# Gate vectors of a decoder layer: a selection by f32 matmuls, or a spread by DMA through rows in DRAM

**Profiler page.** How to read it: one execution, slowest core, us unless ns; L and a number is a source line. 1 busy time by engine, 2 the same in 40 slices (tenths; PEclk the granted TensorE clock), 3 DMA queues, 4 the chain that set the end, 5 groups by cost and what they waited for, 6 DMA issues and landing times.

```text
span 885.6 us, 18899 instructions; the slowest of 8 cores (881.1 to 885.6 us)
## 1 busy us (share of the span) xinstructions
PE 805.1 (91%) x6867; PEld 552.2 (62%) x6966; DVE 368.8 (42%) x705; ACT 312.7 (35%) x800; POOL 238.5 (27%) x266
## 2 busy tenths in 40 slices
PE   0379979899979999999999999999999999999995
PEld 0334556577757777686666666666666666666663
DVE  0224725546464665562334253252532534425231
ACT  2245343436563554543223232232322322223121
POOL 2300336547665646642011020020200202002021
PEclk9999999999999999999999999999999999999998
DMA  8999512856422886599932002030020200201010
GB/s 191 168 183 172 100 52 72 186 196 121 97 58 74 208 156 134 143 157 189 176 81 95 1 26 72 1 96 1 5 91 1 95 2 1 95 1 48 1 47 25
DMA packets 16976, 80.19 MB, mean 91 GB/s; under 512 B 2020, under 2 KB 2804, under 8 KB 12152
## 3 DMA queue, kind: packets, MB, share of 16 engines
q0 software_dynamic: 5616, 39.36, 26.7%
q1 hardware_dynamic: 11272, 39.64, 13.6%
HBM read 96.65 MB, written 20.12 MB: 132 GB/s over the span
## 4 chain that ended last, share of the span: by engine, by line
PE 87%; DMA 4%; issue 2%; DVE 2%; ACT 2%; POOL 1%; SPq 0%; POOLq 0%; DVEq 0%; ACTq 0%
PE pb L546 55%; PE pb L741 26%; DMA wmix<-w_in_vg 2%; DMA wg_sb<-w_gate_up 2%; PE pb L592 1%; PE pb L633 1%; PE pb L575 1%; PE pb L656 0%; PE pb L702 0%; PE pb L669 0%; PE pb L671 0%; ACT late L972 0%; DVE hT L1215 0%; DVE late L1313 0%; PE pb L684 0%
## 5 line engine op out<-in xcount | busy, mean ns | idle before, releaser
L546 PE MATMUL pb<-h2T,wmix 128*128 128x256 bf16 (+3 forms) x1285 | 157.0, 280 | 6.7 <-DMA wmix<-w_in_vg 6.4
L1609 POOL TENSOR_TENSOR xr<-xr,tmpG 128x512 f32<-128x512 f32 x34 | 42.1, 1269 | 397.2 <-DVE tmpG L1373 397.2
L546 PEld LDWEIGHTS pb<-h2T,wmix 128*128 128x128 bf16 (+1 forms) x1288 | 120.6, 98 | 42.3 <-issue 9.3
L546 PE MATMUL pb<-h2T,wpre 128*128 128x256 bf16 (+1 forms) x1152 | 124.7, 267 | 0.0
L1013 ACT ACTIVATE er<-pb 128x512 f32<-128x512 f32 x68 | 40.7, 598 | 227.1 <-PE pb L546 227.1
L546 PEld LDWEIGHTS pb<-h2T,wpre 128*128 128x128 bf16 x1152 | 107.5, 98 | 18.5
L546 PE MATMUL pb<-hT,wmix 128*128 128x128 bf16 (+1 forms) x1768 | 111.5, 224 | 4.8 <-POOL hT L1507 2.8
L546 PEld LDWEIGHTS pb<-hT,wmix 128*128 128x128 bf16 (+1 forms) x1768 | 104.4, 100 | 9.0 <-issue 6.1
L1013 ACT ACTIVATE u_p<-pb 128x512 f32<-128x512 f32 x68 | 40.6, 598 | 81.6 <-PE pb L546 81.6
L1363 DVE SCALAR_TENSOR_TENSOR hT<-pb,er 128x512 bf16<-128x512 f32 x28 | 19.3, 691 | 90.0 <-ACT er L1013 90.0
L1554 POOL TENSOR_TENSOR xr<-xr,tmpG 128x512 f32<-128x512 f32 x30 | 37.8, 1266 | 70.0 <-DVE tmpG L1287 70.0
(11 more groups left out here) (202 smaller groups left out, 1149.4 us busy)
## 6 DMA issues: line engine op xcount, KB each, us to landing
wpre<-w_ada POOLq DMA_DIRECT2D x12, 1024.0 KB, 15.9
xr<-x_spill SPq DMA_DIRECT2D x17, 512.0 KB, 3.3
yp<-xr SPq DMA_DIRECT2D x16, 512.0 KB, 2.7
x_spill<-xr SPq DMA_DIRECT2D x15, 512.0 KB, 4.8
xr<-xp SPq DMA_DIRECT2D x11, 512.0 KB, 4.4
wpre<-w_up POOLq DMA_DIRECT2D x4, 1024.0 KB, 11.0
wmix<-w_up POOLq DMA_DIRECT2D x4, 1024.0 KB, 20.7
wmix<-w_down POOLq DMA_DIRECT2D x4, 1024.0 KB, 20.0
```

Of the source, the lines that this page charges most:

```text
L546: m = pe.matmul(out, lhsT=lhsT(kc), rhs=rhs(kc), start=(kc == 0), stop=(kc == nk - 1))
L1609: pool.tensor_tensor(out=x[:, half * 512:(half + 1) * 512], in0=x[:, half * 512:(half + 1) * 512], in1=tmpG[:, half * 512:(half + 1) * 512 ...
```

**Timings so far.**

| | us |
|---|---|
| median of 3 runs | 888.48 |
| all runs | 887.67, 888.48, 962.55 |
| the profiled execution's own time | 887.16 |
| its span on the slowest core | 885.6 |
| TensorE busy (share of the span) | 805.1 (91%) |
| VectorE busy | 368.8 (42%) |
| ScalarE busy | 312.7 (35%) |
| GpSimd busy | 238.5 (27%) |
| TensorE's share of the chain that ended last | 87% |
| of it the `sel` matmuls, line 575 | 0.7% |

**Task.**

```python
mod = (jax.nn.silu(c) @ w_ada + b_ada)[:, None, :]        # c: (sequences, 1024)
sh1, sc1, g1, sh2, sc2, g2 = jnp.split(mod, N_MOD, axis=-1)
h = rmsnorm(x, norm1_g) * (1 + sc1) + sh1
m, gla_new, conv_new = mixer(h, gla_state, conv_state, ...)
x = x + g1 * m
h = rmsnorm(x, norm2_g) * (1 + sc2) + sh2
f = jnp.square(jax.nn.relu(h @ w_up)) @ w_down
x = x + g2 * f
```

**Change tried.** The selection matmuls and ScalarE's copies are left out. The bias is added in the product `mod` itself: a ninth matmul with one contraction row (a row of 17 ones and the bias row, both f32, at partition 32) joins the eight bf16 ones in PSUM. VectorE copies the 17 rows to `modc` as before; SyncE stores them to an internal DRAM tensor and loads them from there into `G_p` with a step of zero over 128 partitions, and into `G_s` with each row repeated 8 times. The readers of `G` wait for these loads. The diff, without the list entries of ScalarE's and the banks' order, and the semaphores' declaration:

```diff
@@ -52,11 +52,7 @@
     s = np.arange(128)[:, None]
     t = np.arange(128)[None, :]
     cf[:, C_ID:C_ID + 128] = (s == t)
-    cf[0, C_EP:C_EP + 128] = 1.0
-    cf[17, C_EP:C_EP + 128] = 1.0
-    cf[17, C_ES:C_ES + 128] = 1.0
-    for q in range(16):
-        cf[1 + q, C_ES + 8 * q:C_ES + 8 * q + 8] = 1.0
+    cf[32, C_EP:C_EP + 17] = 1.0
     cf[:, C_SMT:C_SMT + 16] = (np.arange(128)[:, None] // 8 == np.arange(16)[None, :])
     cb = np.zeros((128, NCB), np.float32)
     cb[:, CB_ID:CB_ID + 128] = (s == t)
...
@@ -171,8 +163,6 @@
             yield "att", 3
             yield "oT", 2
             yield "bB", 3
-            yield "sel", (4, 0)
-            yield "sel", (4, 1)
             yield "C", k
         yield "o", k - 1
         if k == SPOS + 1:
@@ -182,9 +172,6 @@
             yield "kv", k - 1
         if mid is not None:
             yield "out", mid
-        if k == NB:
-            yield "sel", (5, 0)
-            yield "sel", (5, 1)
         if k == LAST:
             yield "T", NT
         yield "r", k
@@ -223,8 +210,6 @@
             yield "up", u
             for n in norms_in(u):
                 yield "T", n
-        if u in SEL_IN:
-            yield "sel", SEL_IN[u]
         yield "down", u - LAG
 
 
...
@@ -329,6 +311,7 @@
     convp = dout("convp", [128, 8])
     glas = dout("glas", [128, 4096])
     convs = dout("convs", [128, 128])
+    gates_d = nc.dram_tensor("gate_rows", [17, 2 * D], F32, kind="Internal").ap()
     x1d = nc.dram_tensor("x1_spill", [NT * 128, D], F32, kind="Internal").ap()
 
     U = bank_uses()
@@ -370,7 +353,7 @@
         wc = cst_f[:, C_WC:C_WC + 12].rearrange("p (j c) -> p j c", j=3)
         modT = sb("modT", [128, 4, 8, 17])
         G = [sb("G_p", [128, D]), sb("G_s", [128, D])]
-        modc = [sb(f"modc{i}", [18, 512]) for i in range(2)]
+        modc = [sb(f"modc{i}", [33, 512]) for i in range(2)]
         scT = sb("scT", [128, 8, 17], BF16)
         fgv = sb("fgv", [128, D])
         v_bf = [fgv[:, 256 * i:256 * (i + 1)].bitcast(BF16) for i in range(2)]
...
@@ -565,14 +549,10 @@
                             group(b, pb[b][:, h * 32:h * 32 + 17], lambda kc: a[:, kc, h * 128:(h + 1) * 128],
                                   lambda kc: scT[:, kc, :], 8, h == 3)
                     else:
-                        group(b, pb[b][0:17, 0:512], lambda kc: scT[:, kc, :], lambda kc: a[:, kc, :], 8)
-                elif what == "sel":
-                    j, g = i
-                    b = take(("sel", i))
-                    emptied(("mod", j))
-                    pe.wait_ge(in_brow, 64 if j >= 10 else 32)
-                    esel = cst_f[0:18, C_EP:C_EP + 128] if g == 0 else cst_f[0:18, C_ES:C_ES + 128]
-                    pe.matmul(pb[b][:, :], lhsT=esel, rhs=modc[j % 2][:, :], start=True, stop=True).then_inc(full[b], 1)
+
+                        pe.wait_ge(in_brow, 64 if i >= 10 else 32)
+                        group(b, pb[b][0:17, 0:512], lambda kc: scT[:, kc, :] if kc < 8 else cst_f[32:33, C_EP:C_EP + 17],
+                              lambda kc: a[:, kc, :] if kc < 8 else modc[i % 2][32:33, :], 9)
                 elif what == "bT":
 
                     pe.wait_ge(in_cst, CONSTS_IN)
...
@@ -845,14 +819,6 @@
                     act.activation(out=ct_e, in_=ct_e, func=AF.Ln, bias=1.0).then_inc(c_exp, 1)
                     act.wait_ge(c_exp, 2)
                     act.activation(out=ct_e, in_=ct_e, func=AF.Exp, scale=-1.0).then_inc(c_sig, 1)
-                elif what == "sel":
-                    j, g = i
-                    filled(("sel", i))
-                    b = U["sel", i][0]
-                    if j == 10 and g == 0:
-                        emptied(("out", LAST, 0))
-                        emptied(("out", LAST, 1))
-                    act.activation(out=G[g][:, (j % 2) * 512:(j % 2 + 1) * 512], in_=pb[b][:, :], func=AF.Copy).then_inc(free[b], 1)
                 elif what == "sg_cast":
                     act.wait_ge(in_sg, 16)
                     for g in range(4):
@@ -1178,7 +1144,7 @@
                                           in1=V(cst_f[:, C_BA + 4 * i:C_BA + 4 * i + 1], [[1, 4], [0, 17]]), op=ALU.add).then_inc(free[b], 1)
                     else:
                         if i >= 10:
-                            filled(("sel", (i - 6, 1)))
+                            dve.wait_ge(out_g[i % 2], 16)
                         dve.tensor_copy(out=modc[i % 2][0:17, :], in_=pb[b][0:17, 0:512]).then_inc(free[b], 1)
                 elif what == "modpost":
                     slot, last = (0, 1) if i == 0 else (2, 7)
@@ -1283,7 +1249,7 @@
                             filled(("kvs", 7))
                         take_tmp(half)
                         tmp_read[half] = (x1_added, 2 * i + 1 + half)
-                        emptied(("sel", (5, 1)))
+                        dve.wait_ge(in_g, 64)
                         dve.tensor_tensor(out=tmpG[:, half * 512:(half + 1) * 512], in0=pb[b][:, :],
                                           in1=G[0 if i != SPOS else 1][:, half * 512:(half + 1) * 512], op=ALU.mult).then_inc(free[b], 1)
                 elif what == "att":
@@ -1363,7 +1329,7 @@
                         dve.scalar_tensor_tensor(out=aT[i % 5][:, f * 512:(f + 1) * 512], in0=pb[b][:, :], scalar=0.0,
                                                  in1=rl[(n - 1) % 2], op0=ALU.max, op1=ALU.mult).then_inc(free[b], 1)
                 elif what == "evac":
-                    emptied(("sel", (11, 1)))
+                    dve.wait_ge(in_g, 128)
                     for t, j in enumerate(block_tiles(i)):
                         for half in range(2):
                             b = U["down", i, t, half][0]
@@ -1637,8 +1603,26 @@
                 sp.wait_ge(x1_added, 2 * (j + 1))
                 sp.dma_start(out=x1d[j * 128:(j + 1) * 128, :], in_=xr[x_slot(j)]).then_inc(out_x[x_slot(j)], 16)
 
+            def store_gate(j):
+
+                emptied(("mod", j))
+                c0 = (j // 6) * D + (j % 2) * 512
+                sp.dma_start(out=gates_d[:, c0:c0 + 512], in_=modc[j % 2][0:17, :]).then_inc(out_g[j % 2], 16)
+
+            def load_gate(j):
+                sp.wait_ge(out_g[j % 2], 16 * (j // 6 + 1))
+                c0 = (j // 6) * D + (j % 2) * 512
+                hs = slice((j % 2) * 512, (j % 2 + 1) * 512)
+                prompt = bass.AP(gates_d.tensor, gates_d.offset + c0, [[0, 128], [1, 512]])
+                sample = bass.AP(gates_d.tensor, gates_d.offset + 2 * D + c0, [[2 * D, 16], [0, 8], [1, 512]])
+                sp.dma_start(out=G[0][:, hs], in_=prompt).then_inc(in_g, 16)
+                if j == 4:
+
+                    filled(("att", NB - 1))
+                sp.dma_start(out=G[1][:, hs], in_=sample).then_inc(in_g, 16)
+
             def load_brow(j):
-                sp.dma_start(out=modc[j % 2][17:18, :], in_=b_row[:, j * 512:(j + 1) * 512]).then_inc(in_brow, 16)
+                sp.dma_start(out=modc[j % 2][32:33, :], in_=b_row[:, j * 512:(j + 1) * 512]).then_inc(in_brow, 16)
 
             sp.dma_start(out=ct_sb, in_=cT).then_inc(in_cT, 16)
             for n in range(2):
@@ -1652,7 +1636,9 @@
             load_x(6)
             sp.dma_start(out=u_s0, in_=sconv).then_inc(in_us, 16)
             for j in (4, 5):
-                filled(("sel", (j, 1)))
+                store_gate(j)
+            for j in (4, 5):
+                load_gate(j)
                 load_brow(j + 6)
             for k in range(5, NT + 1):
                 for j in late_outs(k) if k < NT else (LAST - 1,):
@@ -1680,6 +1666,11 @@
                     sp.wait_ge(out_cp, 16)
                     sp.dma_start(out=fg_row, in_=bass.AP(fing.tensor, fing.offset, [[0, 128], [1, D]])).then_inc(in_fg, 16)
             store_x1(LAST)
+
+            for j in (10, 11):
+                store_gate(j)
+            for j in (10, 11):
+                load_gate(j)
             load_x(LAST + 5)
             for j in range(NT):
                 n = NT + j
```

More of the change, by code:

```diff
@@ L77, in block_tiles @@
     return [j for j in (2 * b, 2 * b + 1) if j < NT]
-SEL_IN = {5: (10, 0), 6: (10, 1), 7: (11, 0), 8: (11, 1)}
 def evac_after(u):
@@ L260, in bank_uses @@
     for what, i in pe_order():
-        if what in ("bgz", "bgu", "bqk", "bH", "bC", "bB") or (what in ("v", "r") and i < NB) or (what == "mod" and i in (4, 5)) \
-                or (what == "sel" and i[0] < 10):
+        if what in ("bgz", "bgu", "bqk", "bH", "bC", "bB") or (what in ("v", "r") and i < NB) or (what == "mod" and i in (4, 5)):
             use((what, i), FIRST[ring_first[0] % 5])
@@ L275, in bank_uses @@
             use(("T", i), bank)
-        elif what == "sel":
-            use(("sel", i), next_up())
         elif what == "out":
@@ L465, in build_program @@
         relu_done = sem("relu_done")
+        in_g, out_g = sem("in_gates"), [sem(f"out_gates{i}") for i in range(2)]
         block = E(nc.Block())
```

**Effect.** Run time went up by 0.68%.

The changed kernel takes 894.65 us (median) against 888.99 us for the kernel before on the same chip: ratio 1.0068, with a 95% interval of 1.0046 to 1.0089. It is slower by some 6 us. The profiled execution took 894.21 us, and its slowest core, core 5, has a span of 892.7 us with TensorE busy for 810.8 us (91%); before, it was core 0.

What follows compares the result with a forecast made beforehand. The prediction took TensorE to bound the kernel where the change acts; stage gains and losses, the MLP's gain turned wait and a slower clock were summed to -1 to +3 us, giving 889 us, range 883.5 to 893.

Steps and rivals of the forecast that it cites:

- The mechanism: Start of the MLP: two gate stores and four 256 KB loads queue ahead of a second-pass tile's load, delaying it.
- the MLP's gain: In the MLP: removing the f32 products that spread the gate gains 5.1 us, which becomes a wait for the late tile.
- That step: Start of the MLP: tile lands at 456 to 458.5 us, transposes at 459 to 461.5, TensorE ready near 455.
- Four issues cost about 1.8 us.: SyncE, start of the MLP: issuing four gate loads before the second-pass tile's load costs about 1.8 us.
- 1 MB ahead of it some 3 us more in part overlapping.: DMA, start of the MLP: gate loads ahead of the tile's load add some 3 us, in part overlapping.
- About 3 us for norm and scaling.: Start of the MLP: from the tile's landing to its transposes, norm and scaling take about 3 us.
- The lower clock behind the wait: In the MLP: a TensorE that stood idle may run some 2 us slower behind the wait.
- The sum: Whole kernel: the prediction's terms together were put at -1 to +3 us.
- The first and the second stage: First stage: 1.5 to 3 us net gain without selection products; second stage: 2.4 us loss for two bias products.

**Why the time was not what the prediction said.**

The forecast was 889 us, in a range up to 893; the kernel takes 894.65 us.

**The main cause is the late tile 21.** At the start of the MLP SyncE waits for two gate stores and issues four gate loads of 256 KB before it issues the load of the fifth tile of the second pass (tile 21); TensorE, rid of its selection products, comes to that tile's transposes early (at 452.7 us instead of 458.3) and waits 8.5 us for it (mean of the cores), and its clock is lower behind the wait. With that one load moved ahead of the gate loads, and everything else as in the changed kernel, the time fell from 894.65 to 888.42 us. With the second gate alone spread by DMA it was 897.64 us, with the first alone 884.77 us.

**The mechanism was foreseen; its size was not.** The prediction named the gate stores and loads ahead of that tile, and said that the MLP's gain would become a wait. It put the tile's landing 2.5 to 5 us later than before (456 to 458.5 us) and the transposes at 459 to 461.5 us, against 460.06 on the core that it read, a shift of -1 to +1.5 us; with TensorE ready near 455 us that is a wait of 4 to 6.5 us. Measured, as a mean of the cores, the landing (the start of the tile's norm) shifts by 6.0 us and the transposes by 3.0 us, from 458.3 to 461.2, and the wait is 8.5 us. As a mean of the cores, the tile had been ready some 1 us further ahead of TensorE than on the core that it read, which absorbed part of the error. That step failed, and three of its terms were too small:

- *"Four issues cost about 1.8 us."* The load was issued 26.5 us after the store of tile 16 (the last tile that the second stage stores), where it had been 23.0, so 3.5 us later. The four issues take 2.4 us from the first gate load to the tile's load, with a wait for the second gate store among them, and the first gate store lands, on average, 1.0 us after the point at which the tile's load could have gone.
- *"1 MB ahead of it some 3 us more in part overlapping."* It did not overlap: from issue to norm 6.9 us and not 3.5. The Trainium skill, "DMA: Bandwidth & Descriptors", section "Queues, rings and completion order", says that the descriptors of one queue are consumed in order on each DMA engine. The traces fit that: 3.2 us to land with nothing ahead, 6.8 us with the gate loads ahead, on the slowest core of each.
- *"About 3 us for norm and scaling."* From the norm's start to the transposes it is 4.6 us on every core of the changed kernel. The norm takes 1.8 us on ScalarE (460.09 to 461.92 us on core 5), but ScalarE's ReLU and VectorE's products for a slice of the MLP stand next, and VectorE's scaling only behind them, at 463.77 us. These engines, too, run their lists in order, and that work had been kept back by the same wait. The kernel before shows it already: on the core that the prediction read, the norm starts at 453.54 us and VectorE's scaling ends at 457.95, 4.4 us later:

```profile
456.61 0.68 DVE L1363 SCALAR_TENSOR_TENSOR hin<-pb,u_p 128x512 bf16<-128x512 f32 x1
457.21 0.74 DVE L1195 TENSOR_SCALAR xn<-xr,ss 128x1024 bf16<-128x1024 f32 x1
```

**The lower clock behind the wait** was put at 2 us, with no row named for it; the rest of the span behind the tile's transposes takes 2.5 us longer (428.1 us instead of 425.6). That term held.

**The sum** does not follow from its terms. A shift of the transposes by -1 to +1.5 us, 2 us for the clock, and -0.6 to +0.9 us carried over from the first two stages add up to +0.4 to +4.4 us, not to "-1 to +3"; the forecast of 889 us lies near the low end of that.

**The first and the second stage** did a little better than said. The first stage gained 3.7 us, not 1.5 to 3; the second lost 1.9 us for its bias products, not 2.4, and 1.2 us more, mostly for a clock that fell behind a wait for GpSimd, which the prediction did not have. In sum some 0.8 us were left at the end of the second stage, where the prediction's terms come to between -0.9 and +0.6.

**Why the moved load does not win the 5.1 us of the MLP.** In the kernel before, the tile was ready 3.1 us ahead of TensorE (450.6 + 4.6 against 458.3 us). Only that much of the 5.1 us can be had before the tile becomes the limit, the load then takes 1.6 us longer from issue to norm than before (probably for the gate loads close behind it), and the clock behind the remaining wait of 2.9 us takes 2.0. Averaged over cores and runs the kernel with the load moved takes 882.8 us against 885.0 before, but its slowest core lies 3.8 us above the mean and not 1.9, so the time stays. Issuing the store of tile 16 14 us earlier in addition gave 887.42 us, hardly more; the mean over cores and runs is 881.4 us. Why the tile came only 0.7 us earlier there is open: the DMA engines were full, and the edit had also put a load of 512 KB ahead of the tile. How much of the wait a kernel without the gate loads near this point would keep was not tried.

**What to carry to other kernels.**

Work moved from a saturated engine to DMA is not free if it enters an in-order issue queue ahead of a load that has a deadline: write down what stands behind it in that queue, when each of these is needed, and how far ahead it was ready (here 3.1 us). Put the load with the nearest deadline first; the gate rows were needed only at the end of the first block. Where the next limit is 3 us away, count a saving of 5 us as 3 at most, and subtract what the clock takes behind a wait. And read the time from a load's landing to its use off the trace, with what else stands in the engines' lists (4.6 us here, put at 3).

**What the runs showed that I had not expected.**

- A bias product with one contraction row and 17 output rows takes as long as a selection product of 18 rows onto 128: its two records have a median of 593 ns each against 587 ns. Both stream 512 f32 columns.
- The price of a wait behind the wait itself comes as a step. In the two kernels with the tile's load moved, eight cores waited 0.6 to 2.1 us for the tile and took 425.9 to 426.2 us from its transposes to the end; the other eight waited 2.4 to 3.9 us and took 427.4 to 428.8 us. Without a wait it is 425.6 us.
- The gate store of the first stage, 34 KB from 17 partitions, is issued at 114.83 us on core 5, and the load that waits for it goes at 122.16, 7.3 us later (5.5 us as a mean of the cores). The Trainium skill, "DMA: Bandwidth & Descriptors", section "Why a DMA increments its semaphore by 16 and not by 1", says that such a DMA is spread over the largest number of DMA engines up to 16 that divides its rows; for 17 rows that is one. No row here shows it: two loads of 512 KB, issued just ahead in the same queue, land in a median of 6.0 us on that core, so the time may be theirs.
